# Modulation parts of layer 0's projection: row blocks multiplied and summed on VectorE, partitions summed on TensorE

### What does this kernel compute?

```python
for l in range(DEPTH):                        # DEPTH = 2, D = 1024
    mod = jnp.split((jax.nn.silu(c) @ ada_w[l] + ada_b[l])[:, None, :], 6, axis=-1)
    mod_c = jnp.split(jax.nn.silu(c_ctx) @ ada_w[l] + ada_b[l], 6, axis=-1)
    h = modulate(x, norm1_g[l], mod[0], mod[1])
    hc = modulate(xc, norm1_g[l], mod_c[0], mod_c[1])
    y, yc = token_mix(h, hc, ...)             # p = h @ w_in[l]; three head groups; attention, GLA
    x = x + mod[2] * (y @ w_out[l])
    h2 = modulate(x, norm2_g[l], mod[3], mod[4])
    x = x + mod[5] * peer_ffn(h2, ...)        # gathers of expert rows
    ...                                       # the same for the context in layer 0
return rms_norm(x, final_g)
```

### What does the change do?

VectorE now takes each loaded block, multiplies it by one column of `silu` per stream (a per-partition scalar) and adds it to a running sum of 128 x 2048 per stream, so 80 passes over 2048 columns. The sums lie in four of the six `scratch` rows that the normalisation has used. When the eight blocks of a part are in, TensorE sums over the partitions with a stationary operand of ones and zeros (`stream_rows`, two columns), eight matmuls a part. The 40 steps are spread over items 6 to 38, 33 items, where they were one an item from item 4 on, the last three at item 41. A buffer of the ring is free when VectorE has taken it. TensorE's partition sum stands one item after the item in which a part ends, VectorE's addition of the bias one item later.

```diff
--- before.py
+++ after.py
@@ -391,7 +391,7 @@
     t1 = NT - HIDDEN if last else NT
     EARLY = min(t1 - 1, BANKS)
     TABLES_AT = [[], [], [0, 1], [2, 3], [4, 5], [6], [7]]
-    ADA_FROM, PARTS = 4, ((0, 1), (0, 2), (1, 0), (1, 1), (1, 2))
+    ADA_FROM, ADA_ITEMS, PARTS = 5, 33, ((0, 1), (0, 2), (1, 0), (1, 1), (1, 2))
     with Stage(nc, f"proj{l}") as st:
         acc = st.ps("acc", [P, BANKS, 512])
         ws = [st.sem(f"w{i}") for i in range(WR)]
@@ -401,7 +401,9 @@
             ada, rows = st.sb("ada", [P, AR, ADA_PART]), st.sb("rows", [P, 2, 512])
             mod = st.ps("mod", [P, 512])
             adas = [st.sem(f"ada{i}") for i in range(AR)]
-            used, added, stored = (st.sem(x) for x in ("used", "added", "stored"))
+            used, added, stored, taken, chosen = (st.sem(x) for x in ("used", "added", "stored", "taken", "chosen"))
+            sums = scratch[:, 0:4].rearrange("p (v x) d -> p v (x d)", v=2)
+            stream_rows = st.sb("streamrows", [P, 2, 2])
             biases = [st.sem(f"biases{b}") for b in range(2)]
             table = scratch[:, 5, 0:14 * GRID_W].rearrange("p (r c) -> p r c", c=GRID_W)
             table_in, table_out, windowed = (st.sem(x) for x in ("tablein", "tableout", "windowed"))
@@ -465,28 +467,39 @@
             def _(pool):
                 if not first:
                     return
+                nc.gpsimd.memset(stream_rows[:], 0.0).then_inc(chosen, 1)
+                pool.wait_ge(chosen, 1)
+                for v in range(2):
+                    nc.gpsimd.memset(stream_rows[:, v, v:v + 1], 1.0).then_inc(chosen, 1)
                 for n in range(DEPTH * HEADS):
                     pool.wait_ge(table_in, 32 * (n + 1))
                     nc.gpsimd.tensor_tensor(table, bcast(m.window, 1, 14), table, ALU.subtract).then_inc(windowed, 1)
 
             ADA_N = len(PARTS) * KD if first else 0
 
+            def ada_done(i):
+                return min(max(i - ADA_FROM, 0) * ADA_N // ADA_ITEMS, ADA_N)
+
             def ada_steps(i):
-
-                if i < ADA_FROM:
-                    return range(0)
-                last_step = ADA_N if i == len(work) - 1 else min(i - ADA_FROM + 1, ADA_N)
-                return range(min(i - ADA_FROM, ADA_N), last_step)
+                return range(ada_done(i - 1), ada_done(i))
+
+            def parts_ended(i):
+                return [n // KD for n in ada_steps(i) if n % KD == KD - 1]
 
             @block.tensor
             def _(pe):
                 for i in range(EARLY, len(work)):
                     product(pe, i)
-                    for n in ada_steps(i):
-                        pe.wait_ge(adas[n % AR], 16 * (n // AR + 1))
-                        if n and n % KD == 0:
-                            pe.wait_ge(added, 4 * (n // KD))
-                        ada_strips(nc, m, mod, ada[:, n % AR], n % KD).then_inc(used, 1)
+                    for p in parts_ended(i - 1):
+                        pe.wait_ge(chosen, 3)
+                        pe.wait_ge(taken, 2 * KD * (p + 1))
+                        if p:
+                            pe.wait_ge(added, 4 * p)
+                        for v in range(2):
+                            for strip in range(4):
+                                mm = nc.tensor.matmul(mod[32 * strip:32 * strip + 2], stream_rows[:, v], sums[:, v, 512 * strip:512 * strip + 512],
+                                                      start=v == 0, stop=v == 1)
+                        mm.then_inc(used, 1)
 
             @block.scalar
             def _(act):
@@ -499,7 +512,7 @@
                     ada_bias(act, m, rows[:, p], *PARTS[p], biases[p])
                 for n in range(ADA_N):
                     if n >= AR:
-                        act.wait_ge(used, n - AR + 1)
+                        act.wait_ge(taken, 2 * (n - AR + 1))
                     p, k = n // KD, n % KD
                     if p and k == KD // 2:
                         act.wait_ge(added, 4 * p)
@@ -520,11 +533,23 @@
                     dve.wait_ge(prods, i + 1)
                     nc.vector.tensor_copy(PR[:, t, c0:c0 + wd], acc[:, i % BANKS, 0:wd]).then_inc(ev, 1)
                     for n in ada_steps(i):
-                        if n % KD < KD - 1:
-                            continue
-                        p = n // KD
+                        p, k = n // KD, n % KD
+                        dve.wait_ge(adas[n % AR], 16 * (n // AR + 1))
+                        if n == 0:
+                            dve.wait_ge(ht[0], NT)
+                            dve.wait_ge(ht[1], NT)
+                        if p and k == 0:
+                            dve.wait_ge(used, p)
+                        for v in range(2):
+                            if k:
+                                dve.wait_ge(taken, 2 * n - 1 + v)
+                                nc.vector.scalar_tensor_tensor(out=sums[:, v], in0=ada[:, n % AR], scalar=m.silu[:, v, k:k + 1], in1=sums[:, v],
+                                                               op0=ALU.mult, op1=ALU.add).then_inc(taken, 1)
+                            else:
+                                nc.vector.tensor_scalar(sums[:, v], ada[:, n % AR], m.silu[:, v, k:k + 1], None, ALU.mult).then_inc(taken, 1)
+                    for p in parts_ended(i - 2):
                         dve.wait_ge(biases[p % 2], 64 * (p // 2 + 1))
-                        dve.wait_ge(used, n + 1)
+                        dve.wait_ge(used, p + 1)
                         for strip in range(4):
                             row = rows[32 * strip:32 * strip + 2, p % 2]
                             nc.vector.tensor_tensor(row, row, mod[32 * strip:32 * strip + 2], ALU.add).then_inc(added, 1)
```

### What does the profiler show before the change?

How to read it: one execution, slowest core, us unless ns; L and a number is a source line. 1 busy time by engine, 2 the same in 40 slices (tenths; PEclk the granted TensorE clock), 3 DMA queues, 4 the chain that set the end, 5 groups by cost and what they waited for, 6 DMA issues and landing times. The chain is left out here.

```text
span 4964.9 us, 35255 instructions
## 1 busy us (share of the span) xinstructions
PE 2333.0 (47%) x11617; PEld 1095.5 (22%) x11617; DVE 2606.9 (53%) x5995; ACT 439.8 (9%) x915; POOL 2534.5 (51%) x2656
## 2 busy tenths in 40 slices
PE   7996997252062052051164397788425025025025
PEld 3434754110010010010022363465301001001001
DVE  2116668644745745835745600556962762862840
ACT  1005621000000000000000000352100000000000
POOL 1101105566666666666666544020666666666665
PEclk9996998676576585575576698789657567557567
DMA  6840027899999999999999988102999999999998
GB/s 228 254 151 20 2 101 277 323 353 381 364 346 386 353 357 380 361 363 377 360 384 397 349 317 341 45 20 100 360 353 363 381 358 365 376 359 364 381 367 321
DMA packets 450770, 1494.08 MB, mean 301 GB/s; under 512 B 59506, under 2 KB 92230, under 8 KB 443934
## 3 DMA queue, kind: packets, MB, share of 16 engines
q0 software_dynamic: 368640, 1342.34, 71.2%
q1 hardware_dynamic: 45800, 74.83, 4.5%
q10 hardware_dynamic: 36150, 74.65, 4.5%
HBM read 1475.51 MB, written 16.14 MB: 300 GB/s over the span
## 5 line engine op out<-in xcount | busy, mean ns | idle before, releaser
L1736 POOL DMA_INDIRECT experts_U<-in_peer_u_dram,experts_expert x768 | 732.2, 953 | 855.3 <-PE experts_acc L1955 456.4
L2282 DVE CUSTOM_DVE_ANT_0 experts_U<-experts_U,experts_acc 128x1024 f32<-128x1024 f32 x768 | 918.1, 1218 | 136.3 <-issue 110.9
L2282 DVE CUSTOM_DVE_ANT_0 experts_V<-experts_V,experts_acc 128x1024 f32<-128x1024 f32 x512 | 612.1, 1219 | 661.7 <-DMA experts_V<-in_peer_u_dram,experts_expert 556.0
L1743 POOL DMA_INDIRECT experts_V<-in_peer_v_dram,experts_turned x640 | 605.1, 945 | 425.6 <-issue 170.7
L1743 POOL DMA_INDIRECT experts_U<-in_peer_v_dram,experts_turned x640 | 608.6, 951 | 286.2 <-issue 174.2
L2098 PE MATMUL experts_pair<-small,experts_w 128*128 128x128 f32 x10 | 4.6, 460 | 1561.3 <-DVE experts_w L2241 853.0
L2112 PE MATMUL experts_acc<-experts_V,experts_lent 128*32 128x512 f32 x2560 | 494.2, 841 | 328.2 <-DMA experts_V<-in_peer_v_dram,experts_turned 268.6
L2112 PE MATMUL experts_acc<-experts_U,experts_lent 128*32 128x512 f32 x2560 | 467.3, 778 | 301.6 <-DMA experts_U<-in_peer_v_dram,experts_turned 236.0
L1736 POOL DMA_INDIRECT experts_V<-in_peer_u_dram,experts_expert x512 | 480.1, 938 | 212.9 <-issue 117.5
L2098 PEld LDWEIGHTS experts_pair<-small,experts_w 128*128 128x128 f32 x10 | 1.8, 178 | 1564.1 <-DVE experts_w L2241 854.8
L427 PE MATMUL proj_acc<-W,HT 128*128 128x512 f32 (+2 forms) x832 | 327.2, 548 | 3.9 <-DMA W<-in_w_in_dram 2.5
(11 more groups left out here) (272 smaller groups left out, 2993.7 us busy)
## 6 DMA issues: line engine op xcount, KB each, us to landing
proj_ada<-in_ada_w_dram ACTq DMA_DIRECT2D x40, 1024.0 KB, 5.4
W<-in_w_in_dram SPq DMA_DIRECT2D x9, 2048.0 KB, 10.7
experts_U<-in_peer_u_dram,experts_expert POOLq DMA_INDIRECT x768
experts_QT<-in_w_in_dram ACTq DMA_DIRECT2D x12, 960.0 KB
experts_V<-in_peer_v_dram,experts_turned POOLq DMA_INDIRECT x640
experts_U<-in_peer_v_dram,experts_turned POOLq DMA_INDIRECT x640
PR<-in_ada_w_dram SPq DMA_DIRECT2D x8, 1024.0 KB, 17.4
experts_U<-in_w_out_dram SPq DMA_DIRECT2D x4, 2048.0 KB, 11.5
```

The costliest lines, as they stand in the source:

```text
L1736: pool.indirect_dma_start(into, None, u_rows, bass.IndirectOffsetOnAxis(ap=s.expert[:, j % 2, k:k + 1], axis=0)).then_inc(done, 16)
L1743: pool.indirect_dma_start(into, None, v_rows, bass.IndirectOffsetOnAxis(ap=s.turned[:, j % 2, e:e + 1], axis=0)).then_inc(done, 16)
L2282: nc.vector.tensor_tensor_reduce(out=rows, in0=rows, in1=h_bank(), scale=1.0, scalar=0.0, op0=ALU.mult, op1=ALU.add, accum_out=s.dots[:, j ...
```

### How fast was the old version?

| what | value |
|---|---|
| median of three | 4969.27 us |
| profiled execution | 4966.73 us, its span 4964.9 us |
| TensorE, VectorE, GpSimd, ScalarE busy | 2333.0, 2606.9, 2534.5, 439.8 us |
| L427, the projections' matmuls (both layers) | 327.2 us in 832 records |
| TensorE's granted clock, mean of the span | 0.711 of full speed |
| HBM read and written | 1475.51 MB, 16.14 MB |

### What happened to the run time?

Change in run time: +0.23%.

The changed kernel took 4977.19 us (median of 42 runs) where the kernel before took 4964.74 us (median of 42): the ratio is 1.0023, 95% interval 1.0015 to 1.0031, so about 11 us slower, where a gain of about 20 us had been forecast. The profiled execution took 4972.47 us.

What follows compares the result with a forecast made beforehand. TensorE was taken to bound the stage: 19 us less from item 17 to 41, 10 us less in the tail. With VectorE's chain it ends near 353 us, some 20 us before 372.5 us; likeliest 4949 us, range 4935 to 4967.

Steps and rivals of the forecast that it cites:

- What TensorE gains: From item 17's eviction to item 41's, TensorE's time without modulation steps falls from 192.9 to 174 us, 19 us less.
- The 348 us: The stage's end if TensorE alone set the pace, set against near 353 us with VectorE's work counted.
- VectorE's 353 us: Stage's end when TensorE's last partition sum waits for VectorE and products 40 and 41 follow: 334 + 2.3 + 13.7 + 3.
- The tail: After the stage's last product, 14.3 us of steps, bias and store fall to about 4 us: 10 us less.
- The length of the passes: A VectorE pass over 2048 columns takes an estimated 2.35 us, 4.7 us a step, 188 us in all.
- The rival that the prediction named: VectorE's passes take 3 us from GpSimd and load contention; stage ends some 30 us later, about 4980 us; slower 0.09.
- VectorE's chain: From item 6 (about 109 us) to item 38: 188 us passes, 20 evictions, 11 bias additions; 329 us without waits.
- VectorE's waits: Some 5 us for loads into the ring of two, mostly in items 6 to 17, on top of 329 us.
- "No gain" in items 6 to 17: In items 6 to 17 VectorE paces the cheap products, so these items gain nothing.

### Why was the prediction wrong?

The prediction said 4949 us, about 20 us faster, and the kernel became about 11 us slower (ratio 1.0023, 1.0015 to 1.0031).

**The main cause.** The change moves 186 us of passes onto VectorE, in the same in-order queue as the evictions that TensorE needs, and so makes VectorE set the pace; and it makes the two engines stop for each other at each part end, because TensorE's partition sum stands directly behind the next product and waits for VectorE's last pass. With passes cut to a quarter of their columns (the rest of the sum left out) the next stage started at 336.1 us instead of 382.3 us: VectorE's time is what is waited for. With the partition sums one item later and alternating between two places for the running sums, all work kept, it started at 356.5 us and the kernel took 0.998 of the time before (0.9966 to 0.9994): 25.8 us of the stage are those stops and what they drag along. The kernel before started its next stage at 372.5 us, so with the stops mostly gone the change is a small gain. A second, smaller part of the loss is that VectorE's passes and GpSimd's table operations lengthen each other: with the table operations cut to 64 of 896 columns (the rest of each table left as loaded) the next stage started 11.5 us earlier.

**What TensorE gains: right in its terms, with a wrong sum.** The prediction put a product without a modulation step at 6.87 us and a partition sum at about 2.3 us, so that from item 17's eviction to item 41's TensorE needs 174 us instead of 192.9. With VectorE's passes cut to a quarter, 21 products and four sums took 152.3 us, which is 6.87 us a product and 2.0 us a sum. With the partition sums one item later and in two places, all work kept, the whole way from item 17 to item 41 took 171.7 us. In the changed kernel it took 190.2 us: 2.6 us of the forecast 19 us were gained. The 348 us that the prediction gives for the stage's end by TensorE alone do not follow from its terms: 165.3 + 174 + 4 are 343 us, and 372.5 less 19 and less 10 come to the same. The forecast does not use the 348 us, since it goes by VectorE's 353 us.

**The tail: right.** Forecast to fall from 14.3 us to about 4 us, it fell to 2.2 us (from item 41's eviction at 380.19 us to 382.35 us).

**The length of the passes: the sum right, by two errors that cancel.** The forecast of 2.35 us a pass and 188 us in all met 186.1 us. But ten first passes, which have one tensor to read, took 1.28 us each (10.7 us less in all), and the others averaged 2.53 us instead of 2.34 because those beside GpSimd's table operations took up to 4.17 us. With the tables cut to 64 columns, the passes took 173.9 us and the next stage started 11.5 us earlier. The rival that the prediction named, passes of 3 us from contention, was thus the wrong size, though its cause was real. Its outcome, a stage that ends some 30 us later than forecast and a time of about 4980 us, is close to what was measured (29 us, 4977.19 us), but that is luck: the passes were not 3 us long, and the 52 us that it adds to VectorE's chain would have moved the end by about as much, and not by 30 us. The Trainium skill, "VectorE: DVE Perf Modes", section "The perf-mode tier table (the rule you actually need)", has 1227 ns for a `tensor_scalar` and 2293 ns for a `tensor_tensor` over 2048 fp32 elements in SBUF; the trace agrees, with 1282 ns for the first passes and a median of 2344 ns for the others, which read two tensors. The Trainium skill, "SBUF — State Buffer", section "SBUF: two separate sides", says that VectorE operations with two SBUF inputs and GpSimd operations that read SBUF take one port pair in turns, each for its whole instruction; this case's trace fits, with a pass lengthened by 1.83 us where a table operation alone takes 2.08 us, and table operations at a mean of 3.46 us. For the operations over 64 columns it does not fit in full: they were recorded at 1.92 us, mostly beside a pass, and no pass was longer than 2.41 us.

**The step that failed: VectorE's waits.** The prediction added up VectorE's chain (188 us of passes, 20 of evictions, 11 of additions) and put 5 us of waits on top, so that its last pass ended near 334 us. The passes ended at 361.35 us: the waits were 40.8 us. The 5 us had been meant for loads, which took 13.3 us; 13.0 us for the partition sums and 14.5 us for products had no term at all. (Of the 35.8 us more than forecast, an earlier start by 2.3 us, passes 1.9 us shorter and neighbouring instructions that overlap by some 4 us in all give 8 back, which leaves the 27 us.) It had noticed one such wait, of the last partition sum for VectorE, and had charged it to TensorE once; that the first pass of every next part waits back for TensorE, and that TensorE has no finished products in stock after its stop, was missed. Moving the sums one item later took the wait for products from 14.5 to 1.0 us and the stage's end 15.9 us forward. The stage ended 29 us after the forecast 353 us, 27 us of them from this chain and 2 us behind it, where the last sum took 3.6 us instead of 2.3 and the last two products 15.1 us instead of 13.7, and the tail 2.2 us instead of 3.

**"No gain" in items 6 to 17: wrong.** It was a loss of 24.6 us (item 17's eviction at 189.95 us instead of 165.33). The prediction's own prices point to a loss there: 13 steps at 4.7 us, 5 us of evictions and 3 us of additions after 109 us are 178 us, 12 us late before any wait. TensorE's products are short there and VectorE's passes are not; one part end, where TensorE stood idle for 19.8 us, five of the eight collisions with GpSimd and 7.2 us of load waits come on top, and TensorE's granted clock was 0.92 and then 0.84 of full speed between 110 and 200 us where it had been 1.00. With the later sums and two places item 17's eviction came at 182.62 us, with the table operations cut to 64 columns at 182.00 us, and with passes cut to a quarter at 167.41 us. So 7.3 of the 24.6 us go with the stops, and most of the rest with the length of the passes; a gain in these items came in none of the runs.

**What stays open.** How the 25.8 us divide between the stops proper and the lower granted clock was not separated. Between 200 and 260 us it was 0.87 in the changed kernel and 1.00 in the version with later sums and two places; between 140 and 200 us it was 0.84 and 0.86, so there the stops do not account for it. In the changed kernel a partition matmul took 1032 ns on average, and 591 ns in the second and fourth sum of the other version. The later sums came with a later store (step 6 of the next part instead of step 4) and later bias additions, which were not tried by themselves. The share of the load waits that comes from the ring of two buffers was not tried either. In the changed kernel the two longest, 4.33 and 3.73 us, follow loads that ScalarE issued at 175.71 and 282.32 us right behind a store, and 5.6 and 1.0 us after a 2 MB chunk of `w_in` was issued; the blocks were there some 8 us later, where the median load landed in 4.9 us. Which of the two delays them is open. The positions rest on one trace of each kernel.

### What carries over to other kernels?

When work moves from one engine to another, adding up the receiver's busy time gives only a lower bound. Walk through one hand-over in both directions: who waits at that place of each in-order queue, what lies finished in stock behind it (here at most one product), and what the other engine can do meanwhile. A join that the slower engine feeds belongs one item later in the faster engine's queue, and its operand needs a second place; here the first was worth 15.9 us, the second 9.9 us after it, and the second alone nothing.

### What did the runs show of the hardware?

- VectorE's pass with two tensors from SBUF and GpSimd's `tensor_tensor` lengthen each other: passes of 2.34 us took up to 4.17 us, table operations of 2.08 us took 3.46 us on average. With the table operations over 64 columns instead of 896 the stage, which VectorE paced, ended 11.5 us earlier.
- The same multiplication over 128 x 2048 fp32 took 1.28 us with one tensor input and 2.34 us with two, so the first pass of each part is nearly half as long as the rest.
- GpSimd's table operation was recorded at 1.92 us on average over 64 columns and at 2.08 us over 896 columns in the kernel before, so its recorded time hardly depends on its columns here. The shorter ones did not lengthen VectorE's passes (at most 2.41 us).
- With VectorE ahead of it in the chain, TensorE ran between 110 and 200 us at a granted clock of 0.92 and 0.84, that is partly at the lower of its two levels (1.2 and 2.4 GHz), with an idle time of 19.8 us ahead of a partition sum in it. The sums' matmuls of 512 columns had a median of 1057 ns over the stage, where those of the kernel before had 592 ns.
